# A two-layer streaming encoder step on eight cores: scaling of the relative biases, order of blends, weight splits and output products

## The chip, the cores and the metric

One Trainium2 chip, eight cores, one launch of the same program on all of them, each core with its own data. The metric is the time of the launch in microseconds (us) on the device, that of the slowest core. Engine names: PE is TensorE's matmul side and PEld its weight loads, DVE VectorE, ACT ScalarE, POOL GpSimd, SP SyncE, which here issues nearly all DMAs.

## The reference

Two layers on a prompt of 1024 tokens and a sample of 64 tokens with 512 cached positions; model width 1024, head width 64, feed-forward width 2816, all in fp32.

```
layer 0: aq ak av iq ik iw bq bk bv = rmsnorm(h) @ w_in_even
         A (8 heads, 2 kv heads): score = sum_n w * relu(iq . ik); each query keeps the top 256 keys; softmax over those
         B (8 heads): own chunk of 64 and the 8 before it, logits * HEAD_DIM**-0.5 + rel_bias[clip(k - q)], softmax
layer 1: q k v = rmsnorm(h) @ w_in_odd
         C (16 heads, 2 kv heads): own chunk and the 2 before it, softmax with a learned sink per head
both:    h += concat(heads) @ w_out ; h += (silu(x @ w_gate) * (x @ w_up)) @ w_ffn_out, x = rmsnorm(h)
```

Queries and keys of A, B and C are normed per head; those of A, C and the indexer are also rotated. Outputs are the new rows of `h`, keys and values.

## The kernel before

**Tiles.** Each core owns one tile of 128 prompt tokens (slot `OWN`) and also works on the tile before it (`HALO`), since layer 1 needs its keys; on core 0 the halo tile holds the 64 sample tokens. Slots 2 to 5 can be caches or computed, so there DVE adds the computed keys, times a per-core factor `computed` of 0 or 1, onto the loaded cache: a **blend** (`blend`, L1519). The widths of the moving operand are N0 = 256 tokens in layer 0 and N1 = 160 in layer 1: the own tile and 32 of the halo columns (`take_columns` L1551, `take_queries` L1542 and `take_heads` L1563 pack half of the last 64 tokens there, or the sample).

**Weights.** fp32 precision comes from three products, hi x hi, hi x lo and lo x hi. Each weight chunk (128 x up to 2048, 1 MB) is loaded by SP into one of four `raw` buffers, ACT copies it to `w_hi` (L405), and POOL and DVE subtract to get `w_lo` (L410). `pool_share` (L417) says how many columns POOL does; DVE does the rest (`split_lo_rest`), where the chunk is shared at all. From the first feed-forward weights on, every chunk is shared, 5/8 POOL and 3/8 DVE, and half and half from the second feed-forward stage on. Chunk indices: `PROJ`, `OUT`, `UP`, `DOWN` of each layer; layer 1's projection has six chunks, the last four of 2048 columns.

**Order on each core.** There are four stages a layer. (1) `project`: units of one column group and one slot (`UNITS`, 26 in layer 0: `ikv` x8, `iq` x2, `bk` x6, `bv` x6, `bq` x2, `aq` x2; 6 in layer 1: `ckv`, `cq0`, `cq1`, each own then halo). PE makes the product, ACT the squares (`p_sq`), DVE their sums (`sums`), POOL the inverse root (`rstd`), DVE norms and rotates (`finish`), PE turns the result (`turn`, two units later), ACT copies it out (`turned_out`) or DVE blends it in. During units 12 and 13 PE also makes 32 score pieces, ACT applies relu and DVE sums them. From unit 12 on DVE makes a binary search for the 256th score of the halo tile, one comparison of 896 scores a bit, ACT one for the own tile (`own_items`), placed between the other work by the tables `ITEMS_AFTER`, `OWN_AFTER` and `ITEMS_AT_STEP`. (2) `attention`: 16 steps of two heads in layer 0 (B own, B halo, A halo, A own, four each), 6 steps of four heads in layer 1 (C own x4, then C halo x2). In iteration n PE makes logits of step n, then what is due of `turn`, the inverse sums' transposes (`turn_inverses`), the product with the values of step n - `pv_lag` and the transposes of the probabilities of step n - `tr_lag`; DVE masks and takes the maximum (`mask_logits`, L1659), ACT makes exponentials, copies transposes to `PT` and the high part of the output (`out_hi`), POOL its low part (`out_lo`) and, in the B steps, bias plus band mask (`biased`, tiles `added`). A steps need the finished search of their tile. (3) `out_project`: eight output tiles m, each from two halves of the heads (`o_hl[0]`, `o_hl[1]`), PE first making the early half of tiles 0 to 3. (4) `ffn`: 22 up chunks, then eight output tiles of two down chunks.

Each engine's program is in order, and a wait stops all that stands behind it. Biases are scaled by 8 (ACT, L1073), since the mask instruction multiplies logits plus bias by -1/8.

## Time and profile before

| | us |
|---|---|
| timed, median of 2 runs | 781.25 (769.28 and 793.23) |
| profiled execution, time | 743.79 |
| profiled execution, span of the slowest core | 741.8 |
| spans of the eight cores | 736.7 to 741.8 |
| granted clock of the cores, mean | 0.979 to 0.984 |
| busy PE / PEld / DVE / ACT / POOL | 686.6 / 583.1 / 503.3 / 406.3 / 490.1 |
| loaded and stored by DMA | 110.09 MB |

The profile is one execution, on core 0, the slowest; its span runs from the first to the last instruction, and some 2 us lie around it. Stages by the order of time, in us from the start of the span: projection 0 to 190.6, attention 0 to 291.4, output and feed-forward 0 to 505, projection 1 to 539, attention 1 to 575, then output and feed-forward 1. Busy time of PE is modelled and says little of how fast it works; the granted clock does, which is 1.00 for 2.4 GHz and 0.50 for 1.2 GHz. A row of the timeline has the idle time of its engine just before it in brackets, with the instruction that ended it.

### The profile page before, as it was taken

Reading aid. Unit: us, or ns where it says so; the run is one execution under the profiler, and the core shown is the slowest. Engines: PE = TensorE matmul, PEld = TensorE weight load, DVE = VectorE, ACT = ScalarE, POOL = GpSimd, SP = SyncE. Lnnn points to the kernel's source line nnn. Section 1 sums busy time; section 2 is a strip of 40 time slices with the busy share of each in tenths; the row PEclk is TensorE's granted clock in tenths of the full one; section 3 lists DMA queues with packets and bytes.
Section 4 is the critical chain, followed back from the end, with each engine's and each line's share of the span. In section 5 each row is a group of like instructions: output and inputs, shape, how many; then the busy total and the mean of one; then the engine's idle time right before and its main releaser. Section 6 shows DMA issues by size and latency. Waiting matters only on the chain.

```text
span 741.8 us, 12010 instructions; the slowest of 8 cores (736.7 to 741.8 us)
## 1 busy us (share of the span) xinstructions
PE 686.6 (93%) x4390; PEld 583.1 (79%) x4390; DVE 503.3 (68%) x999; ACT 406.3 (55%) x665; POOL 490.1 (66%) x503
## 2 busy tenths in 40 slices
PE   1988999999898899999999999999867899999998
PEld 1987745888575667888888888888645899999998
DVE  3676487999898951757656664456485479998542
ACT  5732355696695975544444444345378355655451
POOL 2468711707873633569888868877953279999884
PEclk9999999999998999999999999999989999999999
DMA  8944900007201300646455344555342067675671
GB/s 230 292 163 157 315 1 0 30 1 265 83 1 58 110 6 1 216 146 226 171 183 206 127 151 162 189 198 212 121 140 89 1 227 234 259 257 204 198 248 58
DMA packets 21626, 110.09 MB, mean 148 GB/s; under 512 B 2880, under 2 KB 5184, under 8 KB 12480
## 3 DMA queue, kind: packets, MB, share of 16 engines
q1 hardware_dynamic: 19552, 107.69, 42.9%
q10 hardware_dynamic: 2016, 1.64, 0.7%
q8 instruction: 35, 0.57, 0.3%
q14 instruction: 23, 0.19, 0.1%
HBM read 107.02 MB, written 2.29 MB: 147 GB/s over the span
## 4 chain that ended last, share of the span: by engine, by line
PE 69%; DVE 10%; ACT 6%; POOL 3%; issue 3%; DVEq 0%; POOLq 0%; ACTq 0%
PE s_banks L842 15%; PE bank L842 14%; PE s_banks L843 7%; PE bank L843 7%; PE s_banks L768 3%; PE bank L811 3%; DVE flags L1410 3%; PE bank L795 3%; PE s_banks L691 2%; PE bank L670 2%; PE s_banks L841 2%; PE s_banks L693 2%; PE s_banks L692 2%; ACT PT L1113 2%; ACT w_hi L405 1%
## 5 line engine op out<-in xcount | busy, mean ns | idle before, releaser
L410 POOL TENSOR_TENSOR w_lo<-raw,w_hi 128x320 fp32r<-128x320 f32 (+6 forms) x323 | 347.5, 1103 | 145.4 <-ACT w_hi L405 143.8
L405 ACT ACTIVATE w_hi<-raw 128x2048 fp32r<-128x2048 f32 (+3 forms) x102 | 175.4, 1719 | 154.2 <-PE s_banks L841 67.4
L410 DVE TENSOR_TENSOR w_lo<-raw,w_hi 128x768 fp32r<-128x768 f32 (+5 forms) x93 | 115.2, 1238 | 35.7 <-ACT w_hi L405 35.6
L842 PE MATMUL s_banks<-xg_hl,w_hi 128*128 128x512 f32 (+1 forms) x420 | 131.7, 371 | 1.8 <-DVE x L1723 1.8
L843 PE MATMUL s_banks<-xg_hl,w_lo 128*128 128x256 f32 (+1 forms) x420 | 108.8, 259 | 0.0
L842 PE MATMUL bank<-h_hl,w_hi 128*128 128x512 f32 (+1 forms) x336 | 103.6, 372 | 0.0
L691 PE MATMUL s_banks<-w_hi,act_hi 128*128 128x512 f32 (+1 forms) x192 | 75.4, 393 | 15.7 <-POOL w_lo L410 15.7
L842 PEld LDWEIGHTS s_banks<-xg_hl,w_hi 128*128 128x128 f32 x420 | 79.1, 188 | 10.1 <-issue 2.0
L843 PE MATMUL bank<-h_hl,w_lo 128*128 128x256 f32 (+1 forms) x336 | 87.0, 259 | 0.0
L843 PEld LDWEIGHTS s_banks<-xg_hl,w_lo 128*128 128x128 f32 x420 | 79.8, 190 | 1.3
L692 PE MATMUL s_banks<-w_hi,act_lo 128*128 128x512 f32 (+1 forms) x192 | 72.0, 375 | 0.0
L693 PE MATMUL s_banks<-w_lo,act_hi 128*128 128x512 f32 (+1 forms) x192 | 71.9, 374 | 0.0
L842 PEld LDWEIGHTS bank<-h_hl,w_hi 128*128 128x128 f32 x336 | 63.2, 188 | 7.4
L843 PEld LDWEIGHTS bank<-h_hl,w_lo 128*128 128x128 f32 x336 | 63.9, 190 | 0.4
L691 PEld LDWEIGHTS s_banks<-w_hi,act_hi 128*128 128x128 f32 x192 | 38.2, 199 | 30.3 <-issue 26.0
L842 PE MATMUL bank<-xg_hl,w_hi 128*128 128x512 f32 (+1 forms) x196 | 61.7, 372 | 0.0
L843 PE MATMUL bank<-xg_hl,w_lo 128*128 128x256 f32 (+1 forms) x196 | 50.8, 259 | 0.0
L1410 DVE TENSOR_SCALAR_CACHE_REDUCE flags<-score,ranking 128x896 bf16<-128x896 int16 (+2 forms) x40 | 46.9, 1171 | 1.2
L1247 POOL TENSOR_SCALAR head_rstd<-head_ss,tok_eps 128x8 f32<-128x8 f32 (+2 forms) x24 | 9.4, 392 | 56.5 <-DVE head_ss L1447 55.5
L1113 ACT ACTIVATE PT<-bank 128x512 f32<-128x512 f32 (+1 forms) x68 | 33.3, 565 | 16.8 <-PE bank L795 16.7
L693 PEld LDWEIGHTS s_banks<-w_lo,act_hi 128*128 128x128 f32 x192 | 37.7, 197 | 5.3
L692 PEld LDWEIGHTS s_banks<-w_hi,act_lo 128*128 128x128 f32 x192 | 37.9, 198 | 4.3
(214 smaller groups left out, 1441.6 us busy)
## 6 DMA issues: line engine op xcount, KB each, us to landing
raw<-in_w SPq DMA_DIRECT2D x66, 1024.0 KB, 5.7
raw<-in_w SPq DMA_DIRECT2D x32, 704.0 KB, 4.4
x_stage<-in_x_slots SPq DMA_DIRECT2D x8, 512.0 KB, 8.6
raw<-in_w SPq DMA_DIRECT2D x2, 656.0 KB, 10.9
consts<-in_consts SPq DMA_DIRECT2D x1, 1037.5 KB, 14.3
bias<-in_bias SPq DMA_DIRECT2D x1, 1028.0 KB, 7.9
score<-in_a_mask SPq DMA_DIRECT2D x1, 1024.0 KB, 4.9
kT_b<-in_cache_b_kT SPq DMA_DIRECT2D x1, 1024.0 KB, 10.7
```

Source lines behind the costliest of these rows:

```text
L405: act.activation(w_hi[i % RING][:, 0:w], raw[i % RING][:, 0:w], ACT.Copy).then_inc(hi_made, 1)
L410: return eng.tensor_tensor(w_lo[i % RING][:, c0:c1], raw[i % RING][:, c0:c1], w_hi[i % RING][:, c0:c1].bitcast(F32), ALU.subtract)
L691: pe.matmul(out, x_hi(k), hi, start=(k == 0), stop=False)
L692: pe.matmul(out, x_lo(k), hi, start=False, stop=False)
L693: mm = pe.matmul(out, x_hi(k), lo, start=False, stop=(k == KT - 1))
L768: mm = pe.matmul(dst[:, c:c + w], query(job, pair, r), keys(job, pair, r, c // P, w), start=True, stop=True)
L795: mm = pe.transpose(pt_bank(no)[:, P * m:P * m + P], src, ident[:])
L811: mm = pe.matmul(bank(6)[64 * half:64 * half + 64, P * place_:P * place_ + P], values(job, pair, half, b), PT[:, c:c + P], start=(b == 0), ...
L842: pe.matmul(out[:, 0:2 * n], hi, x_hl[:, :, 0:n], start=first, stop=False)
L843: return pe.matmul(out[:, 0:n], lo, x_hl[:, 0, 0:n], start=False, stop=False)
L1113: act.activation(PT[:, c:c + w], pt_bank(no)[:, 0:w], ACT.Copy).then_inc(s.pt_out, 1)
L1410: ins = dve.tensor_scalar(flags, src, b_, None, ALU.is_ge, ALU.add, accum_out=at_least[:, ts])
```

## The change

- The biases stay as loaded; `HEAD_DIM**-0.5` goes into the gain of `bq` instead, and the mask instruction of B multiplies by -1. `bias` and `band_mask` are loaded when unit 19 is done instead of unit 21, and POOL makes the first two `added` tiles ahead of `rstd` of unit 24 instead of unit 25.
- Layer 0's last seam: DVE masks step 0 right after the sums of unit 25, ahead of `finish(24)` and `finish(25)`; the turn of unit 23 goes to bank 7, so that logits of step 0 wait only for unit 22's; ACT makes the exponentials of step 0 ahead of `turned_out(24)`. Counts of ACT's search are spread differently.
- In both projections `blend` stands ahead of `split_lo_rest`; `take_columns` moves from ahead of all sums of layer 1 to behind unit 3's.
- POOL makes 3/8 (two parts) instead of 5/8 (four parts) of the chunks `PROJ[1] + 3` to `OUT[1]`; DVE the rest. `OUT[1] + 1`'s rest moves to attention 1, iteration 0.
- Layer 1 computes `cq1` halo ahead of `cq1` own, and its steps run C own heads 0 to 7, C halo, C own heads 8 to 15. `take_heads` follows: the halo's heads come in with the second group.
- The early halves of the first output tiles move out of `out_project` into the last two iterations of `attention`: tile 0 ahead of the last product with the values, tiles 1 to 3 behind it.
- ACT makes one exponential of a single column at the start of layer 0's down products.

```diff
-         [(0, OWN), (0, HALO), (1, OWN), (1, HALO), (2, OWN), (2, HALO)]]
+         [(0, OWN), (0, HALO), (1, OWN), (1, HALO), (2, HALO), (2, OWN)]]
-OWN_AFTER = {13: 1, 14: 1, 15: 1, **{u: 2 for u in range(16, 22)}, 18: 3, 20: 3, 22: 1, 23: 2}
+OWN_AFTER = {13: 1, 14: 2, 15: 2, **{u: 2 for u in range(16, 22)}, 22: 1, 23: 1, 24: 1, 25: 1}
-..., Plan([Job("C", 0), Job("C", 1)], 2, 3)]
+..., Plan([Job("C", 0, 0), Job("C", 1), Job("C", 0, 1)], 2, 3)]
...
+            if PROJ[1] + 3 <= i < OUT[1] + 1:
+                return CHUNKS[i] * 3 // 8
...
-            return bank(7 if u >= len(UNITS[layer]) - LATE else 3)
+            return bank(7 if u >= len(UNITS[layer]) - LATE - 1 + layer else 3)
...
-            sp.wait_ge(unit_mm, last_unit(0, 3) + 1)
+            sp.wait_ge(unit_mm, last_unit(0, 3) - 1)
             sp.dma_start(bias[:], a["bias"]).then_inc(bias_in, 16)
...
+            def early_products(layer, rows):
+                if 0 in rows:
+                    pe.wait_ge(asem[layer].logit, (4 if layer else 2) * len(PLANS[layer].steps))
+                    pe.wait_ge(heads_kept if layer else asem[0].o_lo, 2)
+                for m in rows:
+                    if m % 2 == 0:
+                        wait_split(pe, OUT[layer] + m // 2)
+                    part_product(layer, m, 1 - layer)
...
-                        pe.wait_ge(tr_out, count_units(turned, layer, len(UNITS[layer]) - 1 - LATE))
+                        pe.wait_ge(tr_out, count_units(turned, layer, len(UNITS[layer]) - 2 + layer - LATE))
...
                     if 0 <= n - plan.tr_lag < n_steps:
                         transpose_probs(n - plan.tr_lag)
+                    if n == n_steps + plan.pv_lag - 2:
+                        early_products(layer, range(1))
+                    if n == n_steps + plan.pv_lag - 1:
+                        early_products(layer, range(1, 4))
...
-                pe.wait_ge(heads_made, (2, 3)[layer])
-                for m in range(4):
-                    if m % 2 == 0:
-                        wait_split(pe, OUT[layer] + m // 2)
-                    part(m, early)
-                pe.wait_ge(heads_made, 4)
+                pe.wait_ge(heads_kept if layer else s.o_lo, 4)
...
-                    if layer == 0 and u == n_units - LATE - 1:
-                        act.wait_ge(bias_in, 32)
-                        act.activation(bias[:], bias[:], ACT.Copy, scale=HD ** 0.5).then_inc(bias_made, 1)
...
-                    if n < LATE:
+                    if n < LATE and (layer or n):
                         store(layer, len(UNITS[layer]) - LATE + n)
                         turned_out(layer, len(UNITS[layer]) - LATE + n)
...
                     if n < n_steps:
                         exps(n)
+                    if n == 0 and layer == 0:
+                        store(0, len(UNITS[0]) - LATE)
+                        turned_out(0, len(UNITS[0]) - LATE)
...
                 h_hi(FUNITS - 1)
+                if layer == 0:
+                    act.activation(own_side[:, 0:1], computed[:, 0:1], ACT.Exp)
...
-                    if layer == 0 and u == len(UNITS[0]) - 1:
+                    if layer == 0 and u == len(UNITS[0]) - LATE:
                         biased(PLANS[0])(0)
                     rstd(layer, u)
...
+                ends, srcs = [[o_hl[r][:, :, :, c:c + SAMPLE // 2] for r in range(2)] for c in (N0 - SAMPLE // 2, P - SAMPLE)]
+                dve.wait_ge(asem[1].o_lo, (1, 2, 4)[g])
+                if g == 0:
+                    dve.tensor_scalar(ends[0], ends[0].bitcast(F32), computed[:, 0:1], None, ALU.mult).then_inc(heads_kept, 1)
+                elif g == 1:
+                    ... ends[0] += srcs[0] * first_core (heads_kept 2); halo_heads = srcs[1] * first_core (heads_kept 3)
+                else:
+                    ... ends[1] = ends[1] * computed + halo_heads (heads_kept 4)
...
                 if layer:
                     token_mean(4, 4, SLOTS)
                     token_factors(4, SLOTS)
-                    take_columns()
...
-                    early = u and (opens_pair or u == n_units - 1 or layer == 0 and len(pieces_in(u)))
+                    early = u and (opens_pair or layer and u == n_units - 1 or layer == 0 and len(pieces_in(u)))
...
                     sums(layer, u)
+                    if layer == 0 and u == n_units - 1:
+                        mask_logits(0, 0)
                     if u and not early:
                         finish(layer, u - 1)
...
+                    blend(layer, u - 2)
-                    if layer and u in (1, 2, 4, 5):
+                    if layer and u in (1, 2, 4):
                         split_lo_rest(dve, PROJ[1] + 3 + u if u < 3 else OUT[1] + u - 4)
+                    if layer and u == 3:
+                        take_columns()
...
                         split_lo_rest(dve, RING + u - last_unit(0, 0))
-                    blend(layer, u - 2)
...
-                    if layer and n == LATE - 1:
-                        take_queries(len(UNITS[1]) - 1)
+                    if layer and n == 0:
+                        take_queries(len(UNITS[1]) - 2)
+                        split_lo_rest(dve, OUT[1] + 1)
...
+            dve.tensor_scalar(column_gain[:, 1:2], column_gain[:, 1:2], HD ** -0.5, None, ALU.mult)
```

## Rows read from the trace of the kernel before

**Rows 1.** The page's chain that ended last: shares by engine

```profile
PE 69%; DVE 10%; ACT 6%; POOL 3%; issue 3%; DVEq 0%; POOLq 0%; ACTq 0%
```

**Rows 2.** Stretches: us; busy of PE, PEld, DVE, ACT, POOL; clock; DMA

```profile
50.60:56.00 5.40, 5.36 (x41) 5.22 (x41) 2.34 (x9) 0.00 (x0) 5.22 (x7) 1.00 0.57 197
63.40:67.40 4.00, 3.98 (x14) 3.13 (x15) 3.63 (x9) 2.01 (x2) 4.00 (x4) 0.57 0.11 26
190.00:226.00 36.00, 29.39 (x233) 20.65 (x231) 33.56 (x74) 30.58 (x71) 30.93 (x33) 0.95 0.01 2
317.00:505.00 188.00, 187.45 (x1067) 163.22 (x1068) 109.23 (x182) 83.17 (x99) 151.05 (x174) 1.00 0.52 178
528.70:531.40 2.70, 2.70 (x6) 2.15 (x7) 0.00 (x0) 0.00 (x0) 2.57 (x5) 0.50 0.62 179
549.00:555.00 6.00, 4.78 (x22) 3.02 (x20) 3.65 (x15) 5.55 (x20) 4.10 (x4) 0.50 0.10 15
579.30:582.60 3.30, 3.30 (x17) 3.30 (x15) 0.00 (x0) 0.00 (x0) 0.00 (x0) 0.50 0.02 5
```

**Rows 3.** Waits of PE: engine, line, releaser: us in total, times, longest

```profile
PE s_banks L657 <- DVE kT_a L1533: 4.5, 2, 2.5
```

**Rows 4.** Timeline, first projection: start, us, engine, line, tiles, [idle before, releaser]

```profile
61.54 1.22 DVE L410 TENSOR_TENSOR w_lo<-raw,w_hi 128x1024 fp32r<-128x1024 f32 x1
...
63.42 0.44 PE L657 MATMUL s_banks<-consts,p_out 128*64 128x128 f32 x4 [2.54 <-DVE kT_a L1533]
...
63.79 2.38 POOL L410 TENSOR_TENSOR w_lo<-raw,w_hi 128x1024 fp32r<-128x1024 f32 x1
```

**Rows 5.** Timeline, from the first projection into attention 0

```profile
186.62 0.69 DVE L1447 TENSOR_REDUCE head_ss<-p_sq 128x8 f32<-128x512 f32 x1 [1.87 <-ACT p_sq L979]
...
196.11 0.70 DVE L1494 TENSOR_TENSOR bank<-bank,head_rstd 128x512 f32<-128x512 f32 x1 [1.39 <-POOL head_rstd L1250]
...
198.96 0.81 DVE L1683 CUSTOM_DVE_ANT_0 L<-s_banks,added 128x640 f32<-128x640 f32 x1
```

**Rows 6.** Timeline, tail of attention 0 and output projection 0

```profile
288.93 0.63 PE L822 MATMUL bank<-consts,inv 128*128 128x128 f32 x4 [0.84 <-ACT PT L1113]
...
308.31 1.63 DVE L410 TENSOR_TENSOR w_lo<-raw,w_hi 128x768 fp32r<-128x768 f32 x1
```

**Rows 7.** Timeline, second projection and the seam into attention 1

```profile
518.59 4.09 POOL L410 TENSOR_TENSOR w_lo<-raw,w_hi 128x320 fp32r<-128x320 f32 x4
...
520.15 0.96 DVE L410 TENSOR_TENSOR w_lo<-raw,w_hi 128x768 fp32r<-128x768 f32 x1
...
525.31 3.34 POOL L410 TENSOR_TENSOR w_lo<-raw,w_hi 128x320 fp32r<-128x320 f32 x4
...
528.70 0.79 PE L691 MATMUL bank<-w_hi,xg_hl 128*128 128x512 f32 x1 [2.64 <-POOL w_lo L410]
...
533.69 0.69 DVE L1447 TENSOR_REDUCE head_ss<-p_sq 128x8 f32<-128x512 f32 x1 [5.87 <-ACT p_sq L979]
...
544.10 1.28 ACT L1089 ACT_TABLE_LOAD   x1
...
547.46 0.66 PE L660 MATMUL bank<-consts,p_out 128*128 128x128 f32 x4 [2.95 <-DVE p_out L1517]
...
550.86 1.94 PE L795 MATMUL bank<-consts,L 128*128 128x128 f32 x8 [1.22 <-issue]
```

**Rows 8.** Timeline, tail of attention 1 into output projection 1

```profile
573.16 0.63 PE L822 MATMUL bank<-consts,inv 128*128 128x128 f32 x4 [0.83 <-ACT PT L1113]
...
576.14 1.40 POOL L1315 TENSOR_TENSOR o_hl<-y,o_hl 128x256 fp32r<-128x256 f32 x2 [4.12 <-ACT o_hl L1124]
...
576.90 1.51 DVE L1574 SCALAR_TENSOR_TENSOR o_hl<-o_hl,ranking 128x256 fp32r<-128x256 f32 x2 [1.02 <-POOL o_hl L1315]
...
577.93 0.39 PE L842 MATMUL s_banks<-o_hl,w_hi 128*128 128x320 f32 x1 [3.12 <-issue]
...
583.70 0.35 PE L842 MATMUL s_banks<-o_hl,w_hi 128*128 128x320 f32 x1
```


## What is predicted, and how it is worked out

> **What bounds the kernel now.** The page comes first: TensorE (PE) carries 69% of the chain that ended last [rows 1]. The table of stretches then says where it is not full. In the first feed-forward stage PE is busy for 187.45 of 188 us at the full granted clock [rows 2], and the second, 142 us, is alike, so nothing that helps another engine there is worth anything. The losses lie in the seams, and PE's rows in the order of time name them: 2.54 us for `kT_a` in the first projection [rows 4], 2.64 us for GpSimd's half of a weight split, 2.95 for VectorE (DVE) in the seam behind it, with another of 2.4 like it [rows 7], and 3.12 ahead of the second output projection [rows 8]. To this comes the clock. After the stalls of 2.54, 2.64 and 3.12 us the granted clock shows 0.57, 0.50 and 0.50 for 4.0, 2.7 and 3.3 us; after the other one for `kT_a`, 1.9 us of their 4.5 [rows 3], which ended at 50.6, it shows 1.00 [rows 2]. A stretch at 0.50 is 1.2 GHz in place of 2.4 and wastes half its length. From 190 to 226 us DVE is the full engine, 33.56 of 36 us [rows 2], because the top-k search of the halo tile must be over before group A's steps.
>
> **Part 1, blends ahead of shares (first projection).** PE's turn of unit 5 waited 2.54 us, until 63.42, for the blend that DVE made behind a weight share of 1.22 us (61.54 to 62.76) [rows 4]. With the blend first, PE goes on 1.1 us earlier. What is late next is GpSimd's half of chunk 3, which it works from 63.79 to 66.17 whatever DVE does [rows 4], while PE wants that chunk half a unit after the turn. Before, low clock carried PE past it. If the shorter stall (1.4 us, below the 1.9 that left the clock full) spares the low stretch, PE stands at 66.2 with the second half of unit 8 still to do, 2.1 us ahead of before. So the gain is 1.1 to 2.1; I take 1.6. It is kept, since unit ends, score pieces and hence DVE's search all follow PE until 184 us. The stall of 1.9 us, behind `first_acc`, stays.
>
> **Part 2, the seam of layer 0.** Removed: one ScalarE (ACT) pass over the biases, which with the search counts ahead of it made DVE wait 1.87 us for unit 24's squares [rows 5]; the query's gain now holds the factor, one tiny DVE instruction at the start. The first two `added` tiles move on GpSimd ahead of `rstd` of unit 24, where it idles; `bias` is asked for two units (11 us) earlier, past nothing but free loads. So GpSimd's `rstd` of unit 25, which DVE awaited 1.39 us at 196.11 [rows 5], comes 2 us sooner. Yet DVE gains nothing: it no longer does `finish(24)` while PE does unit 25, but waits there 3 us for the last squares (190.8), then sums them (0.6), masks step 0 (two heads of 0.81) and finishes units 24 and 25 (2.75 each, as from 196.11 to 198.96), and comes to step 1 at 190.8 + 0.6 + 1.6 + 5.5 = 198.5, against 198.96 [rows 5]. The edit adds a wait: PE's `turn(24)` stands behind `finish(24)`, now 196.0 instead of 192.5, and behind it stand PE's logits of step 1, `turn(25)` and the first transposes; ACT's probabilities come about 1 us later. The cover is DVE: its B steps take 4.7 us each (mask plus five or six search items) against 4.0 of PE. With that cover the cost is nothing; without it 1 to 2 us. Bounds: 0.3 gained, 2.0 lost; I take 0. Spreading the search counts over units 24 and 25 moves work that no one waits for before step 8.
>
> **Part 3, products in the tail of attention 0.** PE waited 0.84 us at 288.93 for ACT's transposed probabilities [rows 6]. The first early product (four pairs of matmuls, 1.4 us by L842's pitch of 0.35 a pair) now stands there, its inputs made long before. It fills the wait; its other 0.6 us come off the block behind. The late half starts behind GpSimd's last `o_lo`, 294.9, still ahead of 296.3. Gain 0.85.
>
> **Part 4, GpSimd keeps 3/8.** Four chunks (second half of `cq0`, both of `cq1`, the first of the output) are split 768 to 1280 columns instead of 1280 to 768. GpSimd takes 4.09 and 3.34 us for its four parts of 320 [rows 7], so two of 384 cost 2.0 to 2.4 (a part of 320 takes 0.84 to 1.02, by columns 1.0 to 1.2 for 384). It starts the first at 518.6, then `rstd` of unit 2 (2.0 us) and a table (0.6), and ends the second at 525.3 to 525.9 in place of 528.65, while PE needs it at 526.1. The stall of 2.64 us goes, and with it the low stretch, 2.7 us at 0.50 [rows 2], half of it wasted: 4.0 us at the end of the projection. DVE's share grows from 0.96 us [rows 7] to 1.5 by columns, or 2.7 where GpSimd runs beside it (a share of 768 took 1.63 us there [rows 6]). For the first three that is covered: DVE waits 5.87 us for squares in this stage, ahead of 533.69 [rows 7]. `take_columns`, ahead of the first sums now, moves into that wait.
>
> The Trainium skill, "SBUF — State Buffer", section "SBUF: two separate sides", has one pair of ports for VectorE and GpSimd, held for a whole instruction by whoever starts first. By that, each of the four longer shares could stand behind a GpSimd part of 1.0 us and hold up the next by 1.5, which would bring 4 us back to the DVE chain; the row of 1.63 against 0.96 agrees that something is waited for.
>
> **Part 5, the seam of layer 1.** With unit 5 ending 4.0 us earlier, DVE's unbroken work from unit 4's sums onward starts 3.7 earlier (the moved columns delay it 0.3), carries one longer share (0.5 to 1.5), and has `OUT+1`'s share (0.95) moved behind: `take_queries`, mask 0 and `finish(5)` come 3.3 to 4.1 earlier. They release `turn(4)` (2.4 us waited) and `turn(5)` (2.95) [rows 7]. The share and the second `take_queries` (0.48), which formerly stood behind mask 1, are now in front of it: mask 1 comes 1.8 to 2.6 earlier. Reordering the last units (halo, then own) lets logits of step 2 go on `take_queries(4)`, and the transposes of step 0, which waited until 550.86 for the last blend [rows 7], go on a plain ACT copy. ACT meanwhile drops its table load, 1.28 us at 544.10 [rows 7]; the load goes to the down products of layer 0, where ACT idles on every chunk. So ACT ends exps 0 and the split behind them 5 us sooner and meets mask 1; exps 1 begin 4.0, or with port trouble 3.3, earlier. I take 3.6 for the whole attention, whose steps go at ACT's pace; bounds 1.8 (mask 1 alone decides) and 4.6 (the clock also stays up: it is 0.50 from 549 to 555 [rows 2]).
>
> The Trainium skill, "ScalarE: Activation LUTs", section "What ACT_TABLE_LOAD costs", gives about 2.66 us for a switch, drain included; the row has 1.28 us, and the next exponential follows 0.02 us behind it. By that figure ACT would gain 1.4 more, and since it waits for mask 1 the sum would stay.
>
> **Part 6, products in the tail of attention 1.** Before, PE stood from 574.81 to 577.93 for `heads_kept` 3, that is behind y, ACT's high part, GpSimd's low part (1.40 for two) and DVE's two blends (1.51) [rows 8]; then 16 pairs took until 583.70, 5.77 us of which 3.3 at 0.50. With the halo's heads in the middle group, `o_hl[0]` is ready in the next to last group: low part by 571.8, blend 0.75, ready at about 572. Block m=0 (1.03 us = (5.77 − 1.65)/4) fills PE's wait of 0.83 at 573.16 [rows 8]; blocks 1 to 3 run from 575.1 to 578.2. The last group's chain is shorter by one blend: pv ends 575.1, y 575.9, high 576.5, low 577.8 (1.27), blend 578.6. So the late half starts at 578.65 where it started at 583.70: 5.05. Without the clock's share (1.65), or with the chain 0.4 later, 3.0.
>
> **Sum** against the profiled execution's span: 1.6 + 0 + 0.85 + 3.6 + 5.05 = 11.1 (parts 4 and 5 are one gain), bounds 1.1 − 2.0 + 0.85 + 1.8 + 3.0 = 4.7 and 2.1 + 0.3 + 0.85 + 4.6 + 5.05 = 12.9. The span goes from 741.8 to 730.7 and the execution from 743.8 to 732.7: a ratio of 0.985. The two timed runs, 769.3 and 793.2, lie 3.4% and 6.6% above the profiled one, with nothing in its trace that says why; the ratio is what carries over. On their median 0.985 gives 769.5.
>
> **Rivals.** *More than the sum* (0.17): ACT's chain in attention 1 also sheds its low clock, 6 us at 0.50, and the waits for it; 4 us more, 15.1 in all, ratio 0.9797, 765.4. For it: 549 to 555 follows just the stalls that go. Against: exps, not PE, set those steps. *Shares eat the gain* (0.17): DVE's four longer shares cost 2.7 each; the one in the seam and the one ahead of the token factors leave 1 of part 5, and the tail blends slip by 1; 7 us, ratio 0.991, 774. For it the 1.63 row; against it DVE's waits in that stage. The port rule named above is this rival. *Slower* (0.03): fewer pauses make the granted clock fall in the feed-forward stage. Every stretch at 0.50 gives back half its length, so it decides from 22 us on and costs over 2% from 52 us on; 52 us give 797. Against it: 188 us at 1.00 [rows 2], and 142 more. The rest, 0.63, is the forecast.
>
> **Numbers.** What a measurement can tell is about 2%. Over 2% faster needs 14.8 us: the first rival and a little of the forecast, 0.2. Slower 0.03, within 2% 0.77. The ratio's own range is 0.98 to 0.994. The time's range must also hold the levels on which it may be taken: from the profiled execution less 13 (731) to the higher timed run less 9 (784).
>
> **What would show it.** Right: PE's wait on `kT_a` at 63 falls to about 1.4 with the clock up; no wait on `w_lo` near 526; PE waits 3 to 4 us at `turn(24)` and group A still starts about 34 us after the last unit; the late half of output projection 1 starts within 0.6 us of the early blocks; the gap from the end of unit 5 to the first product is near 34 us. Wrong: group A's first logits later than that (part 2), a wait on DVE's `w_lo` in the second projection (part 4), stretches of 0.50 in the tails or in the feed-forward stage.

## The result, and the profile after

| | before | after |
|---|---|---|
| timed, median, us | 744.48 (8 runs) | 736.52 (9 runs) |
| ratio of the times, 95% interval | | 0.9896 (0.9883 to 0.9908) |
| span of the slowest core, profiled, us | 741.8 | 733.2 |
| spans of the eight cores, us | 736.7 to 741.8 | 727.9 to 733.2 |
| busy PE / PEld / DVE / ACT / POOL, us | 686.6 / 583.1 / 503.3 / 406.3 / 490.1 | 682.5 / 580.4 / 507.6 / 405.3 / 485.5 |

The change makes the kernel 1.0% faster, 8.0 us, within 2%. Forecast were a ratio of 0.985, a gain of 11.1 us, and a level of 769.5 us that was read from two timed runs 3 to 7% above the profiled one. The kernel before took 743.8, 758.1, 774.5 and 776.3 us in four later runs of one and the same program, so such levels are disturbances of the run and no property of the kernel.

One core is a poor witness of 8 us: the same projection ends at 185.7 on one core and at 190.2 on another. So each stage is read as the median, over the eight cores, of the time between two events of the same core, and the two kernels were profiled again. The late half is the part of the output products that needs the last heads. In us, one number for each profile:

| from ... to | before | after | change | forecast |
|---|---|---|---|---|
| start of unit 5 to start of unit 9, projection 0 | 25.8, 25.9 | 25.5, 25.2, 25.1 | -0.6 | -1.6 |
| last unit of projection 0 to group A's first logits | 44.8, 44.8 | 45.6, 46.2, 45.4 | +0.9 | 0 |
| those logits to the late half of output projection 0 | 62.1, 62.1 | 61.1, 61.1, 61.1 | -1.05 | -0.85 |
| first to last product of projection 1 | 34.0, 33.3 | 30.6, 30.6, 30.6 | -3.1 | -4.0 |
| last unit of projection 1 to the late half of output projection 1 | 44.7, 45.0 | 39.4, 40.5, 40.5 | -4.7 | -4.65 |

The last forecast is part 6's 5.05 plus part 5's 3.6, less the 4.0 of the row above. The changes add up to 8.6 us, near the 8.0 of the times. Both feed-forward stages are unchanged (187.5 and 141.9 us).

The stretches of the changed kernel's slowest core, core 7 (us; busy of PE, PEld, DVE, ACT, POOL; granted clock; DMA share, GB/s):

```profile
50.60:56.00 5.40, 4.66 (x35) 4.38 (x34) 3.17 (x12) 0.33 (x1) 5.13 (x7) 1.00 0.56 197
63.40:67.40 4.00, 3.35 (x18) 2.39 (x15) 3.35 (x10) 2.88 (x5) 4.00 (x3) 1.00 0.01 2
190.00:226.00 36.00, 26.89 (x228) 19.11 (x224) 33.18 (x73) 30.25 (x71) 27.26 (x31) 0.91 0.00 1
...
524.50:530.00 5.50, 4.94 (x24) 3.79 (x23) 3.68 (x9) 1.99 (x4) 5.32 (x8) 1.00 0.55 197
549.00:555.00 6.00, 4.06 (x40) 2.92 (x37) 5.86 (x23) 6.00 (x18) 3.24 (x3) 1.00 0.50 176
575.00:582.00 7.00, 6.97 (x55) 6.97 (x55) 3.90 (x10) 3.66 (x7) 1.34 (x1) 1.00 0.00 0
```

Beside [rows 2]: on this core the low stretches at 63, 529 and 579 are at 1.00 now. The one at 549 has not gone but moved: core 7 is at 0.50 from 538.1 to 541.5 and from 562.0 to 568.8. From the last unit of projection 1 to the last values, the mean time at 0.50 over the eight cores is 8.1, 10.7 and 12.0 us in the three profiles, against 8.5 and 7.7 in the kernel before. And from 190 to 226 the clock fell from 0.95 to 0.91 and PE's busy time from 29.39 to 26.89. PE's waits by engine, line and releaser (total, times, longest) say where:

```profile
PE bank L666 <- DVE p_out L1534: 4.4, 1, 4.4
...
PE s_banks L795 <- DVE neg_max L1643: 3.6, 2, 3.1
...
PE s_banks L663 <- DVE kT_a L1550: 2.2, 2, 1.4
```

The last answers to [rows 3]: 4.5 us are now 2.2. The first is new, PE's turn of unit 24, which stands behind DVE's `finish(24)`.

DVE around the end of projection 0, same core (start, us, engine, line, tiles, [idle before, releaser]):

```profile
189.93 0.69 DVE L1464 TENSOR_REDUCE head_ss<-p_sq 128x8 f32<-128x512 f32 x1 [2.96 <-ACT p_sq L994]
191.00 0.82 DVE L1643 CUSTOM_DVE_ANT_0 L<-s_banks,added 128x640 f32<-128x640 f32 x1 [0.39 <-PE s_banks L795]
...
195.60 0.70 DVE L1511 TENSOR_TENSOR bank<-bank,head_rstd 128x512 f32<-128x512 f32 x1 [0.30 <-DVE p_out L1534]
...
198.94 0.82 DVE L1643 CUSTOM_DVE_ANT_0 L<-s_banks,added 128x640 f32<-128x640 f32 x1 [0.40 <-PE s_banks L795]
```

DVE idles 4.05 us here, against 1.87 + 1.39 = 3.26 in [rows 5], and the mask of step 1 starts 9.7 us behind the last unit (189.26 to 198.94) against 8.8 (190.17 to 198.96).

In projection 1, timelines of POOL and DVE, then of PE:

```profile
516.10 1.56 POOL L1247 TENSOR_TENSOR cos_g<-consts 128x64 f32<-128x64 f32 x1
517.62 0.33 POOL L1247 TENSOR_TENSOR sin_g<-consts 128x64 f32<-128x64 f32 x1
517.90 1.98 POOL L410 TENSOR_TENSOR w_lo<-raw,w_hi 128x384 fp32r<-128x384 f32 x2
519.98 1.39 POOL L1264 TENSOR_SCALAR head_rstd<-head_ss,tok_eps 128x8 f32<-128x8 f32 x1
...
523.62 1.98 POOL L410 TENSOR_TENSOR w_lo<-raw,w_hi 128x384 fp32r<-128x384 f32 x2
525.70 0.27 POOL L1264 TENSOR_SCALAR head_rstd<-head_ss,tok_eps 128x8 f32<-128x8 f32 x1
```
```profile
515.99 1.49 DVE L410 TENSOR_TENSOR w_lo<-raw,w_hi 128x1280 fp32r<-128x1280 f32 x1
...
519.10 2.13 DVE L410 TENSOR_TENSOR w_lo<-raw,w_hi 128x1280 fp32r<-128x1280 f32 x1
```
```profile
525.65 0.50 PE L697 MATMUL bank<-w_hi,xg_hl 128*128 128x512 f32 x1 [0.56 <-POOL w_lo L410]
```

GpSimd's pair takes 1.98 us (forecast 2.0 to 2.4) where four parts took 3.34 [rows 7]. But a table of 0.33 us takes 1.56, and a tiny operation of 0.27 takes 1.39, just while DVE's longer shares run. GpSimd has no pause between them and the second pair, so that pair ends late enough to leave PE a wait of 0.56 us (0.55 to 0.60 on every core of the three profiles).

In the tail of attention 1 and the output projection, PE, POOL and DVE:

```profile
571.55 0.42 PE L873 MATMUL s_banks<-o_hl,w_hi 128*128 128x320 f32 x1
...
573.17 1.28 POOL L1332 TENSOR_TENSOR o_hl<-y,o_hl 128x512 fp32r<-128x512 f32 x1 [5.95 <-ACT o_hl L1136]
...
574.49 0.49 DVE L1595 SCALAR_TENSOR_TENSOR o_hl<-o_hl,consts,halo_heads 128x256 fp32r<-128x256 f32 x1 [2.06 <-POOL o_hl L1332]
...
575.03 0.42 PE L873 MATMUL s_banks<-o_hl,w_hi 128*128 128x320 f32 x1
```

Tiles 1 to 3's early halves run from 571.55 to 574.9 under the chain of y, high part, low part and blend; the late half follows 3.4 us behind the last values, in place of 8.9 [rows 8].

### The profile page after: what moved, and what is told of

The parts are those of the page before. It is cut to its first block and busy times, and to the rows that moved or that the text cites. A ratio compares the mean times of both kernels' runs of the same rounds, so it can differ in the third digit from the quotient of the medians.

```text
span 733.2 us, 12005 instructions; the slowest of 8 cores (727.9 to 733.2 us)
## 1 busy us (share of the span) xinstructions
PE 682.5 (93%) x4390; PEld 580.4 (79%) x4390; DVE 507.6 (69%) x1000; ACT 405.3 (55%) x665; POOL 485.5 (66%) x495
## 3 DMA queue, kind: packets, MB, share of 16 engines
q1 hardware_dynamic: 19552, 107.69, 44.2%
## 5 line engine op out<-in xcount | busy, mean ns | idle before, releaser
L410 POOL TENSOR_TENSOR w_lo<-raw,w_hi 128x320 fp32r<-128x320 f32 (+7 forms) x315 | 335.9, 1093 | 136.6 <-ACT w_hi L405 134.6
L410 DVE TENSOR_TENSOR w_lo<-raw,w_hi 128x768 fp32r<-128x768 f32 (+6 forms) x93 | 120.2, 1293 | 33.9 <-ACT w_hi L405 33.9
L873 PEld LDWEIGHTS s_banks<-xg_hl,w_hi 128*128 128x128 f32 x420 | 79.0, 188 | 10.2 <-issue 2.0
L1362 POOL TENSOR_TENSOR h_hl<-f_h,h_hl 128x256 fp32r<-128x256 f32 (+1 forms) x44 | 45.8, 1042 | 0.0
L1125 ACT ACTIVATE PT<-bank 128x512 f32<-128x512 f32 (+1 forms) x68 | 33.3, 564 | 17.9 <-PE bank L822 17.8
```

The source lines that it names most:

```text
L410: return eng.tensor_tensor(w_lo[i % RING][:, c0:c1], raw[i % RING][:, c0:c1], w_hi[i % RING][:, c0:c1].bitcast(F32), ALU.subtract)
L873: pe.matmul(out[:, 0:2 * n], hi, x_hl[:, :, 0:n], start=first, stop=False)
L1125: act.activation(PT[:, c:c + w], pt_bank(no)[:, 0:w], ACT.Copy).then_inc(s.pt_out, 1)
L1362: pool.tensor_tensor(h_hl[:, u, 1, 0:n], f_h[:, u % 2, 0:n], h_hl[:, u, 0, 0:n].bitcast(F32), ALU.subtract).then_inc(h_lo_made, 1)
```

## The experiments

Ratios are to the kernel before, timed on the same chip, with 95% intervals. Unless said otherwise the edit is to the changed kernel. Stretches are the medians of the table above.

### Which parts carry the gain

**The changed kernel again**, twice (c1, f2):

> The changed kernel itself, as the reference for the three that run beside it: ratio to the kernel before 0.988 to 0.991, group A's first logits 45.5 us behind the last unit of projection 0, the late half of the output projection of layer 1 39.9 us behind the last unit of projection 1.

> The changed kernel itself beside it: ratio 0.988 to 0.990; group A's first logits 45.7 us behind the last unit, the start of unit 9 25.1 us behind that of unit 5.

Ratios 0.988 (0.9858 to 0.9903) and 0.9889 (0.9871 to 0.9907); the stretches are in the table above.

**Part 4 undone** (a4).

```diff
-                return CHUNKS[i] * 3 // 8
+                return CHUNKS[i] * 5 // 8
```
(and four parts again in place of two)

> The changed kernel with GpSimd's share of four chunks of the second projection back from 3/8 to 5/8 (four parts in place of two). Theory: GpSimd's half of the split is late again by 2.6 us near 525 us, and the low granted clock behind it comes back; the second projection lasts 3.8 us longer (34.3 in place of 30.6 us) and what follows it shifts with it: ratio 0.9945. Rival (DVE's longer shares cost what the shorter GpSimd parts gave, 1.0 to 1.5 us for each of four): the projection is longer but attention 1 behind it 3 us shorter, in all within 1 us, ratio 0.990 to 0.991.

Ratio 0.9918 (0.9887 to 0.9948). Projection 1 takes 33.6 us in place of 30.6, and the stretch behind it 39.9, as in the changed kernel. PE's wait is back (core 2), and the clock behind it is at its lower level:

```profile
526.65 0.50 PE L697 MATMUL bank<-w_hi,xg_hl 128*128 128x512 f32 x1 [2.04 <-POOL w_lo L410]
```
```profile
527.90:531.20 3.30, 3.30 (x10) 2.46 (x9) 0.00 (x0) 0.02 (x1) 3.30 (x6) 0.50 0.73 290
```

So part 4 is worth 3.0 us, and DVE's longer shares take nothing back behind it. In the kernel before (four profiles, e3 and d4 among them) the same stage takes 32.6 to 32.7 us on cores that have no low stretch in it and 34.0 to 34.3 on those with one of 3.4 us (two cores with 6.8 us take 35.5), so the gain is 2.1 or 3.4 us by the core.

**Early products out of the tails** (a3).

```diff
-                    if n == n_steps + plan.pv_lag - 2:
-                        early_products(layer, range(1))
-                    if n == n_steps + plan.pv_lag - 1:
-                        early_products(layer, range(1, 4))
...
+                early_products(layer, range(4))
                 pe.wait_ge(heads_kept if layer else s.o_lo, 4)
```

> The changed kernel with the first four early products of both output projections back behind the last values; the halo's place between the own groups stays. Theory (the products are the gain of parts 3 and 6): layer 0's late half comes 1.0 us later (from 61.1 to 62.1 us behind group A's first logits). In layer 1 sixteen pairs of 0.35 us stand behind the last values, 5.6 us, where the chain behind them takes 3.4: 2.2 us later, and up to 3.9 if the clock is low in them as it was before. Sum 3.2 to 4.9 us, ratio 0.994 to 0.996. Rival (the order of the groups is the gain): the late half of layer 1 stays within 0.5 us, ratio 0.991 for layer 0 alone.

Ratio 0.9886 (0.9865 to 0.9906), no longer than with the products in the tails. In layer 0 the late half comes 1.05 us later (62.1), as both theories had it. In layer 1 it comes 39.2 us behind the last unit, as early as with the products in the tail (39.4 to 40.5): so far the rival holds. The values end 35.1 us behind that unit in place of 36.0 to 37.1, and the late half follows them by 4.2 in place of 3.4. (The 0.35 us a pair in the expectation is layer 0's; 160 columns take 0.26.)

It would be easy to read from this that the tile in front of the last values costs in front of them what it saves behind. The cores taken one by one say otherwise: when the last values end goes with the time that PE spent at 0.50 since the last unit, with the tile in front or without.

| time at 0.50 | last values, tile in front (10 profiles) | last values, none in front (a3, c3, c2, d2) |
|---|---|---|
| 3.4 us | 35.1 (3 cores) | 35.0 (15) |
| 6.8 us | 36.0 (17) | 36.0 (6) |
| 10.2 us | 36.2 (20) | 35.6 (1) |
| 13.6 us | 37.1 (37) | 36.9 (10) |

Four such stretches, from the last unit to the last values (a3, core 0; the changed kernel, c1, core 4; d2, core 0; the changed kernel, f2, core 1):

```profile
531.30:566.30 35.00, 24.18 (x218) 17.73 (x216) 26.95 (x84) 26.91 (x78) 16.34 (x17) 0.95 0.34 121
531.80:566.70 34.90, 25.21 (x225) 18.82 (x224) 26.90 (x84) 26.93 (x78) 16.29 (x17) 0.95 0.34 122
529.10:566.00 36.90, 27.66 (x218) 20.24 (x215) 26.99 (x84) 27.09 (x78) 16.25 (x17) 0.81 0.32 115
532.90:570.00 37.10, 28.71 (x226) 21.30 (x224) 26.99 (x84) 27.08 (x78) 16.25 (x17) 0.82 0.35 114
```

So a3 owes its early values to the clock, and at equal clock the tile in front costs 0.2 us at most. It fills PE's wait, which is back in a3 (core 0):

```profile
564.65 0.63 PE L849 MATMUL bank<-consts,inv 128*128 128x128 f32 x4 [0.83 <-ACT PT L1122]
```

The late half then comes 0.5 to 0.7 us sooner: 38.5 against a3's 39.2 at 3.4 us of low clock, 40.5 against d2's 41.0 at 13.6. Why six of a3's cores and all of c3's have only 3.4 us of it is not known: d2 has none of the tiles in front either, and 13.6 us on six cores.

**The early half made late** (c3), the edit above and in layer 1 a wait for all heads:

```diff
-                    pe.wait_ge(heads_kept if layer else asem[0].o_lo, 2)
+                    pe.wait_ge(heads_kept if layer else asem[0].o_lo, 4 if layer else 2)
```

> The changed kernel with the early products of both layers behind the last values and, in layer 1, waiting for all four heads_kept, as if the early half were made no sooner than the late one (what the halo in the last group did before, nearly). Theory (the halo between the own groups is what shortened this tail, by making the early half ready in time): the chain of 3.4 us and 16 pairs of 0.26 (4.1 us) now stand one behind the other, the late half starts 7.5 us behind the last values at the full clock and up to 9.2 at a low one, where it is 4.2 with the early half in time; 3.4 to 5.0 us more than that, ratio to the kernel before 0.994 to 0.997. Rival (the clock or PE's queue sets that tail, not the heads): late half within 1 us of 4.2, ratio 0.990.

Ratio 0.9955 (0.9942 to 0.9967); the late half 44.2 us behind the last unit on all eight cores, 5.0 later than in the run before and as in the kernel before (44.7 and 45.0). PE waits for the heads, then works at a lower clock (core 7; the idle time's releaser is given as issue):

```profile
573.93 0.39 PE L869 MATMUL s_banks<-o_hl,w_hi 128*128 128x320 f32 x1 [3.43 <-issue]
```
```profile
575.30:579.50 4.20, 4.20 (x23) 4.20 (x22) 0.00 (x0) 0.00 (x0) 0.00 (x0) 0.61 0.02 4
```

So most of part 6's gain, 5.0 us, is that one half of the heads is ready before the last group, which the halo's place between the own groups brings; the place of the products adds 0.5 to 0.7 at equal clock. The order of the groups itself was not put back; the wait stands in for it.

**No table load ahead** (d3):

```diff
-                if layer == 0:
-                    act.activation(own_side[:, 0:1], computed[:, 0:1], ACT.Exp)
```

> The changed kernel without the exponential put ahead into the down products of layer 0, so that the table load of 1.28 us stands in the seam of layer 1 again. Theory (the prediction's: ACT waits for DVE's masks there, so the load is mostly hidden): the stretch from the last unit of projection 1 to the last values 0.3 us longer or less (36.5 to 37.3). Rival (ACT sets the pace from the first exponential on): 1.3 us longer, 37.8 to 38.3 us, ratio to the kernel before 0.991.

Ratio 0.9881 (0.9855 to 0.9907), the stretch to the last values 36.7 us: no difference. The load stands in the seam again (core 1's ACT), and is hidden:

```profile
539.36 1.28 ACT L1101 ACT_TABLE_LOAD   x1
540.65 0.51 ACT L1101 ACTIVATE L<-L,neg_max 128x256 f32<-128x256 f32 x1
```

### Part 1

Undone in the changed kernel (a1, the diff), and done alone in the kernel before (d4):

```diff
-                    blend(layer, u - 2)
...
                         split_lo_rest(dve, RING + u - last_unit(0, 0))
+                    if layer == 0:
+                        blend(layer, u - 2)
```

> The changed kernel with part 1 undone: in the first projection the blend of kT_a stands behind DVE's weight share again. Theory, from the changed kernel's trace: what sets the start of unit 9 is GpSimd's half of chunk 3, a fixed time behind unit 6, so part 1 brought 0.3 us only. From the start of unit 5 to the start of unit 9: 25.5 us in the changed kernel (median of the cores), 25.8 here; the whole 0.3 us longer, ratio to the kernel before 0.990. Rival, the prediction's own size of the step: 1.6 us, that stretch 27.1 us, ratio 0.992.

> The kernel before with part 1 alone: DVE's blend of kT_a ahead of its weight share in the first projection. Theory: GpSimd's half of chunk 3, a fixed time behind unit 6, is as late as the blend was, so the start of unit 9 comes 0.3 us sooner at most (25.4 us behind that of unit 5, median of the cores, in place of 25.7); ratio 0.9995. Rival, the prediction's own size: 1.6 us, 24.1 us, ratio 0.998.

Undone: ratio 0.9869 (0.9848 to 0.9891), units 5 to 9 25.3 us. Alone: 0.9989 (0.9975 to 1.0002), 24.8 us. Both times cannot tell the step from nothing, and the medians of one profile scatter by 0.4. Pooled they can: over the 32 cores of four profiles with the blend behind the share the mean stretch is 25.80 us (standard error 0.12), over the 112 cores of fourteen with it ahead 25.07 (0.05). Part 1 is worth 0.7 us on that mean. The two kernels do not agree on it, though: in the kernel before the step takes 25.95 (24 cores) to 24.77 (d4), 1.2 us, and in the changed kernel undoing it takes 25.09 (104 cores) to 25.35 (a1), 0.3 us with a standard error of 0.2. Part of it is the clock: 26 of the 32 cores have a stretch at 0.50 in there, and 46 of the 112.

What is late next was taken away as well, on top of d1 below (e2, and the same kernel again as f1). e2 gave no ratio, and two of its cores, at 0.81 of the clock up to 196 us, are left out.

```diff
             if i == 3:
-                return CHUNKS[i] // 2
+                return CHUNKS[i] // 4
```

> The changed kernel with unit 24 finished ahead of unit 25's sums and the search spread, and with GpSimd's part of chunk 3 cut from half to a quarter (DVE's share grows from 1024 to 1536 columns). Theory: GpSimd's half of chunk 3 is what is late at unit 9 once the blend is ahead, 0.65 us; it goes, but DVE's longer share puts the next blend later by as much as it grows (0.6 to 1.4 us, by the columns): the start of unit 9 comes 24.7 to 25.2 us behind that of unit 5, in place of 25.2; ratio 0.9815. Rival (DVE does not matter there): 24.5 us with PE's wait on w_lo gone, ratio 0.981.

> The changed kernel with unit 24 finished first, the search spread, and GpSimd's part of chunk 3 cut to a quarter, again. Theory: the start of unit 9 comes 24.6 us behind that of unit 5 (25.2 with the half), the wait on w_lo at unit 9 is gone, ratio to the kernel before 0.9815. Rival (DVE's longer share and the next blend take it back): 25.2 us, ratio 0.9823.

f1: ratio 0.9805 (0.9787 to 0.9822) against 0.9823 (0.9805 to 0.984) for d1, which the times alone cannot tell apart; units 5 to 9 24.6 (e2's other six cores) and 24.9 us in place of 25.4, some 0.5 less. The second line is the wait that went, in the changed kernel's slowest core; all its cores have it, and none of e2's and f1's:

```profile
63.13 0.44 PE L663 MATMUL s_banks<-consts,p_out 128*64 128x128 f32 x4 [1.43 <-DVE kT_a L1550]
67.25 0.50 PE L697 MATMUL s_banks<-w_hi,act_hi 128*128 128x512 f32 x1 [0.65 <-POOL w_lo L410]
```

### Part 2, two effects that cancel

**The order undone, the biases still unscaled** (a2):

```diff
-                    early = u and (opens_pair or layer and u == n_units - 1 or layer == 0 and len(pieces_in(u)))
+                    early = u and (opens_pair or u == n_units - 1 or layer == 0 and len(pieces_in(u)))
...
-                    if layer == 0 and u == len(UNITS[0]) - LATE:
+                    if layer == 0 and u == len(UNITS[0]) - 1:
                         biased(PLANS[0])(0)
```

> The changed kernel with part 2's order undone and its unscaled biases kept: DVE finishes unit 24 ahead of the sums of unit 25, and GpSimd makes the first two added tiles behind rstd of unit 24 again. Theory: the order costs, because DVE idles 2.96 us for the last squares and then does two finishes in a row, while GpSimd's rstd of unit 24 stands behind 3.8 us of biases. Here PE's wait of 4.38 us at turn(24) falls below 1, DVE's mask of step 1 comes 2 to 2.5 us earlier after the last unit (now 9.7 us behind it), and group A's first logits come 43.3 us behind the last unit in place of 45.5; ratio to the kernel before 0.987 in place of 0.990. Rival, the prediction's step: DVE's B steps of 4.7 us and its search cover the order, so group A's start stays at 45.5 us and the ratio at 0.990.

Ratio 0.9837 (0.9817 to 0.9858). Group A's first logits come 43.2 us behind the last unit. DVE's waits in the seam, core 7:

```profile
190.25 0.82 DVE L1643 CUSTOM_DVE_ANT_0 L<-s_banks,added 128x640 f32<-128x640 f32 x1 [0.39 <-PE s_banks L795]
...
192.73 0.70 DVE L1511 TENSOR_TENSOR bank<-bank,head_rstd 128x512 f32<-128x512 f32 x1 [0.91 <-POOL head_rstd L1267]
```

**The biases unscaled, and nothing else, in the kernel before** (e3):

```diff
-                        act.activation(bias[:], bias[:], ACT.Copy, scale=HD ** 0.5).then_inc(bias_made, 1)
...
-                        ... add, -HD ** -0.5, 3e38, ALU.add, ALU.min,
+                        ... add, -HD ** -0.5 if job.kind == "A" else -1.0, 3e38, ALU.add, ALU.min,
...
+            dve.tensor_scalar(column_gain[:, 1:2], column_gain[:, 1:2], HD ** -0.5, None, ALU.mult)
```

> The kernel before with its biases left unscaled (the factor in the query's gain), and its order kept. Theory: ACT's pass over the biases made DVE wait 1.87 us for the squares of unit 24 and held GpSimd's additions; without it group A's first logits come 42.9 us behind the last unit in place of 45.0, ratio 0.997. Rival, the prediction's step (DVE gains nothing there, its steps are long enough to cover): 45 us, ratio 1.000.

e3, e4 and e1 have no ratio. The profiled stretch is 42.5 us in place of 44.8, and the kernel before's second profile (e4) agrees with its first:

> The kernel before itself, for a second profile: ratio 1.000; start of unit 9 25.4 to 25.8 us behind that of unit 5, group A's first logits 44.8 to 45.9 us behind the last unit, second projection 33.6 to 34.1 us.

DVE's waits at the seam, core 7 of that kernel:

```profile
184.83 0.69 DVE L1444 TENSOR_REDUCE head_ss<-p_sq 128x8 f32<-128x512 f32 x1 [0.15 <-ACT p_sq L979]
192.74 0.82 DVE L1680 CUSTOM_DVE_ANT_0 L<-s_banks,added 128x640 f32<-128x640 f32 x1 [1.29 <-PE s_banks L768]
```

A ledger of DVE's idle time at the seam separates the kernels as the stretch does: 0.39 + 0.91 = 1.30 us and a stretch of 43.2 (a2); 0.15 + 1.29 = 1.44 and 42.5 (e3); 3.26 and 45.0 (before, e4 and d4, 24 cores); 4.05 and 45.6 (the changed order, 64 cores of eight profiles). The idle times are alike on all cores of each profile: 1.3 to 1.4 in a2 and in e3, 3.3 before, 3.9 to 4.0 in the changed order. So the unscaled biases brought 2.5 us, and the new order cost 2.7 by a2 and 3.1 by e3. DVE is full from 190 us until the search is over, so what it idles there delays group A's start.

The clock has a share in it. Within the changed order the stretch is 44.2 us on the 13 cores with 6.8 us at 0.50, 45.1 with 10.2 (15 cores) and 46.4 with 13.6 (36 cores). In a2 it is 43.0 with 6.8 us (5 cores) and 43.4 with 10.2 (2 cores), in e3 43.0 with 6.8. So at equal clock the order costs 1.2 to 1.8 us, and the rest of its 2.7 goes with more of the low clock. And the ledger holds only where the search items stand alike, as the next runs show.

**Three search items more behind unit 24** (c4), where DVE idles 2.96 us:

```diff
-ITEMS_AFTER = {12: 4, 13: 4, 14: 6, 15: 3, **{u: 10 for u in range(16, 22)}, 22: 3, 23: 3, 24: 3}
+ITEMS_AFTER = {12: 4, 13: 4, 14: 6, 15: 3, **{u: 10 for u in range(16, 22)}, 22: 3, 23: 3, 24: 6}
```

> The changed kernel with three search items (one bit, 1.5 us) more behind unit 24, where DVE idles 2.96 us for the last squares. Theory: group A's start is set by DVE's whole work from there on, search included, so what DVE loses by idling is what part 2 costs; with 1.5 us of it filled, group A's first logits come 44.0 us behind the last unit in place of 45.5, ratio to the changed kernel 0.998. Rival (the chain through PE's turn(24), ACT and GpSimd sets it): no change, 45.5 us, ratio 1.000.

Ratio 0.9817 (0.9803 to 0.9831), 40.8 us in place of 45.4 to 46.2, three times what was expected. The list of the search shows what else moved: step 5 held its five last items, among them the two longest. DVE in the changed kernel, from mask 5 to mask 6:

```profile
219.09 0.82 DVE L1643 CUSTOM_DVE_ANT_0 L<-s_banks,added 128x640 f32<-128x640 f32 x1
...
222.30 2.02 DVE L1450 TENSOR_TENSOR_SCAN mask_cum<-flags 128x896 f32<-128x896 bf16 x1
224.36 2.01 DVE L1452 SCALAR_TENSOR_TENSOR mask_cum<-mask_cum,ranking,score 128x896 f32<-128x896 f32 x1
226.41 0.89 DVE L1454 TENSOR_SCALAR score<-mask_cum,ranking 128x896 f32<-128x896 f32 x1
227.22 0.81 DVE L1643 CUSTOM_DVE_ANT_0 L<-s_banks,added 128x640 f32<-128x640 f32 x1
```

and PE behind it:

```profile
228.09 2.82 PE L795 MATMUL s_banks<-kT_b,qT_b 64*128 64x512 f32 x5 [3.06 <-DVE neg_max L1643]
```

With three items more done by then, the scan falls into step 4. **The same three items in step 0 instead**, the wait left unfilled (e1), and with unit 24 finished first (d1):

```diff
-ITEMS_AT_STEP = [1, 5, 6, 6, 5, 5, 5, 5] + [6] * 4
+ITEMS_AT_STEP = [4, 5, 6, 6, 5, 5, 5, 5] + [6] * 4
```

> The changed kernel with three search items more in step 0 of attention 0 and nothing else. Theory: the spreading is what pays (the scan out of step 5), and the wait of 2.96 us that DVE has ahead of the last sums stays as it is: group A's first logits 42.4 us behind the last unit in place of 45.7, PE's wait of 3 us at 225 gone, ratio to the kernel before 0.985. Rival (filling the wait was the gain): 45.5 us, ratio 0.989.

> The changed kernel with unit 24 finished ahead of unit 25's sums (as before), and three search items more in step 0 of attention 0, so that the scan (2.0 us) falls in step 4 and only the last two items (2.9 us) in step 5. Theory: after the order, what is left of the loss is that five costly items of the halo's search stand in one step, 5, between two masks (7.4 us from mask 5 to mask 6, where the other steps have 4.6): PE waits 3.6 us there and its clock falls. Spread over two steps, that wait and the low stretch near 225 us go: group A's first logits 39.5 to 40 us behind the last unit, ratio to the kernel before 0.979 to 0.981. Rival (DVE is full from 190 us on, so moving items among its steps changes nothing): 42.4 us behind, as with the order alone, ratio 0.984.

e1: 43.6 us, so the spreading is worth 2.1 and the filled wait the other 2.7 of c4. Its PE wait at that place is 1.44 us in place of 3.06 (0.7 on four of its cores). d1: 40.3 us, ratio 0.9823 (0.9805 to 0.984). d1's DVE idles 1.3 us at the seam, as in a2, and its group A starts 2.9 us sooner: that gain is in no ledger of DVE's idle time. It goes with PE's wait for mask 6, which is 3.1 to 3.6 us in a2 and 0.4 or less in d1, and with the low clock behind it.

### The tail of layer 1

c2: the order of a2, and in layer 1 only

```diff
+                    if n == n_steps + plan.pv_lag - 1:
+                        early_products(layer, range(3) if layer else range(1, 4))
...
+                    if layer and m == 3:
+                        part_product(layer, m, early)
```

> The changed kernel with the seam order of before in layer 0 (unit 24 finished ahead of the sums of unit 25, its rstd ahead of the first biases) and, in layer 1 only, three early products behind the last values and the fourth behind the wait for the last heads. Theory: in layer 1 the product in front of the last values holds up the chain behind them by its own 1.0 us; without it the values end 35.3 us behind the last unit in place of 36.5, and three blocks (3.1 us) fit in the chain's 3.4. So the late half starts 1.1 us earlier than in the changed kernel (38.8 us in place of 39.9); with 3.1 us from the seam the whole is 3.8 to 4.2 us shorter than the changed kernel, ratio to it 0.9945. Rival (PE waits for ACT in the tail anyway, so the product there is free): the late half stays at 39.9, ratio to the changed kernel 0.9958.

d2: d1 with all four behind the last values (`range(4)` in place of `range(3)`, and no `m == 3`).

> As the run beside it, with the four early products of layer 1 behind the last values (none in front of them). Theory: the product in front of the last values holds them up by its own 1.0 us and saves 0.7 behind them, so the late half starts 0.3 to 0.5 us sooner, 39.4 us behind the last unit of projection 1 in place of 39.8 or more; ratio to the kernel beside it 0.9995. Rival (PE waits ahead of the last values anyway, so the product there is free and saves 0.7): 0.7 later, ratio 1.001.

c2: ratio 0.9876 (0.9863 to 0.989), where a2 has 0.9837 and the same seam (43.2 us, 42.9 here). The late half starts 39.8 us behind the last unit (its second tile 41.0), as the rival had it, the fourth product stands in a stretch where PE never waits, and the feed-forward stage, 141.9 us in every other kernel, takes 143.4: 3.4 us at its start run at 1.2 GHz on all eight cores (core 3), behind a wait of 1.24 us:

```profile
590.10:593.50 3.40, 3.40 (x17) 3.40 (x15) 1.72 (x2) 1.42 (x1) 1.91 (x1) 0.50 0.94 328
```

d2: 0.981 (0.9791 to 0.9829), late half 41.0 us against d1's 40.5. So the product ahead of the last values is worth 0.5 us in the stretch, as the rival had it, near its 0.7; the times of d1 and d2 cannot tell it. The best versions are c4, d2 and f1, 1.8 to 2.0% faster than the kernel before and 0.6 to 0.9% faster than the changed one.

## Why the prediction was wrong, and where it was right

The gain was overstated, 11.1 us against 8.0, and the steps that failed are the terms of parts 1, 2 and 4, each 0.9 to 1.0 us too good, and the level.

**Level.** Wrong: "on their median 0.985 gives 769.5". The profiled execution had 743.8, and nothing in it explained the other two. 0.985 of 743.8 would have given 732.7, 0.5% from 736.5. The measured time lies in the range only because that was drawn down to the profiled level.

**Part 1.** The step that failed is "the gain is 1.1 to 2.1; I take 1.6"; it measured 0.6 to 0.7. Every piece of the working was there: PE's wait on `kT_a` did fall to 1.43 with the clock up, and GpSimd's half was late next, by 0.65 us. But the stretch of 0.57 at 63.4 in [rows 2] was core 0's: only it and core 5 have one there, and take 26.7 and 26.4 us from unit 5 to unit 9 where the other six take 24.0 to 25.8; the changed kernel has 23.8 to 25.6. A term read from one core went into a sum for all. The 1.1 us without the clock was too much as well for the changed kernel, where undoing the step costs 0.3; why it is worth less there stays open.

**Part 2.** Its 0 came out as 0.6 to 0.9 lost, inside its bounds, but for the wrong reason. The failed step is "Yet DVE gains nothing ... I take 0" with "the cover is DVE". That DVE is the full engine until group A starts was read rightly; it means that what DVE idles ahead of it is lost and what it is spared is won. Unscaled biases spared 1.8 us of idle time (2.5 us of gain, nowhere in the sum), and the order added 2.6 (2.7 to 3.1 lost). The working also made the mask of step 1 start 7.7 us behind the last squares; it was 9.0, mostly since waits of 0.39, 0.30 and 0.40 us between neighbours were left out. PE's wait at `turn(24)` was 4.38 us where 3 to 4 were foretold, and does not matter by itself. The sign "group A still starts about 34 us after the last unit" is a slip: it was 44.8 in the kernel before.

**Part 3.** Right: 1.05 measured, 0.85 forecast, and a3 gives it back in the stretch; a3's time does not show it, as its early values in layer 1 make up for it.

**Part 4.** The mechanism was right, the term of 4.0 measured 2.8 to 3.4 by the medians (3.0 in a4). One part missing is the wait of 0.56 us that stayed. Counted from the first product of the stage (505.0 us on core 0 before, 504.0 on core 7 now), PE wants the second pair at 21.1 us in both kernels; the forecast had it ready at 20.3 to 20.9, and it was ready at 21.6. It was late because GpSimd's small operations stretched to 1.56 and 1.39 us beside DVE's shares. That one share took 2.13 us beside GpSimd's pair and 1.49 elsewhere fits this. The Trainium skill, "SBUF — State Buffer", section "SBUF: two separate sides", has these two engines hold one pair of ports by turns; the rows agree in kind. The other part is core 0's low stretch once more: three to six of eight cores have one there in a profile of the kernel before, and the others gain 2.1 us. As a rival, "shares eat the gain" did not come: a4 finds the stretch behind the projection unchanged.

**Parts 5 and 6.** Their sum was right, 4.7 against 4.65, partly by luck: of two errors one took back the other. Part 5 was a little too good. The last values were to end 0.4 us later behind the last unit than before, when the 4.0 of part 4 are taken off; they end 0.1 to 1.2 later (36.0, 37.1 and 37.1 against 35.9), and "the clock also stays up" did not come. Part 6 was too small: from the last values to the late half it took 8.9 us and takes 3.4, 5.5 in place of 5.05. The heads that are ready earlier carry it (c3: 5.0 us). The step "block m=0 fills PE's wait of 0.83" is borne out at equal clock, by 0.5 to 0.7 us. The gap from the end of unit 5 to the first product is 33.3 to 34.4 us, as foretold (39.0 before). The table load was hidden, as the working had it (d3); the share of the halo and of the other reorderings in the seam was not tried apart.

**Rivals.** "More than the sum" did not come: attention 1 shed none of its low clock. c4 and d1 show that 5 us more lay in the changed kernel's seam and search; PE waits 3.1 to 3.6 us behind the five costly items in the kernel before too, but spreading them there was not tried. "Slower by the clock" did not come. c2 once lost 1.5 us to the clock in the feed-forward stage, but behind a longer pause and not for want of pauses.

## What to carry to other kernels

Where one engine is full until a deadline, make a ledger of its idle time up to there and cost each reordering by that ledger first; then look for a long wait of the engine that it feeds and for low clock behind it, which the ledger does not hold. Look at what the items of a hand-made schedule cost, not at how many a step has: five cheap and five dear ones had the same number. Before a low-clock stretch or a start time goes into a sum, look whether other cores have it. Before two kernels are compared in a stretch, compare the time that they spend in it at the low clock: it moved the last values by 2 us and hid a gain of 0.6. And take the level from the execution whose trace was read.

## What the runs showed of the hardware

- Three search items moved by some us gave 4.6 us. With PE's wait of 3.06 us the low clock behind it (6.8 us on core 7) went as well: in c4 seven cores of eight have none from 215 to 235 us, in the changed kernel all have.
- In attention 1 one and the same program has 3.4 us at 0.50 on one core and 13.6 on another (d2, cores 1 and 0), and its last values end 35.0 and 36.9 us behind the last unit.
- A wait of 1.24 us ahead of the second feed-forward stage was followed by 3.4 us at 0.50 on all cores (c2), one of 1.03 us at the same place by 1.00 in a2 and in the changed kernel.
- A GpSimd operation on 64 columns took 1.56 us in place of 0.33, and one on 8 columns 1.39 in place of 0.27, while a DVE subtraction of 1280 columns ran.
- The same DVE scan took 2.02 us in the changed kernel and 2.33 in c4, the instruction behind it 2.01 and 1.63; what ran on GpSimd beside them was not varied.
